# Weights stored in DRAM as the tiles that the kernel loads, in a two-layer hybrid trunk

**Profile.** How to read it: one execution, slowest core, us unless ns; L and a number is a source line. 1 busy time by engine, 2 the same in 40 slices (tenths; PEclk the granted TensorE clock), 3 DMA queues, 4 the chain that set the end, 5 groups by cost and what they waited for, 6 DMA issues and landing times.

```text
span 1626.3 us, 22748 instructions
## 1 busy us (share of the span) xinstructions
PE 1546.5 (95%) x8636; PEld 1311.1 (81%) x8636; DVE 1302.4 (80%) x1455; ACT 1101.7 (68%) x1299; POOL 30.5 (2%) x37
## 2 busy tenths in 40 slices
PE   7999999999999997999999988999998999898998
PEld 7999869999899984788888766888666788666786
DVE  4887745554688774789888999988999989999986
ACT  4775343333567523677777978878888778888785
POOL 3000000000000003000000000000000000000000
PEclk9999999999999998999999999999999999999999
DMA  9555356555455539699999999999999999999990
GB/s 261 179 162 181 105 185 195 185 186 182 138 174 159 179 112 381 252 357 356 362 346 351 371 371 374 392 359 357 367 375 372 392 356 344 382 364 383 390 362 26
DMA packets 231400, 460.55 MB, mean 283 GB/s; under 512 B 7434, under 2 KB 79478, under 8 KB 231286
## 3 DMA queue, kind: packets, MB, share of 16 engines
q1 hardware_dynamic: 230262, 457.22, 79.1%
q0 software_dynamic: 832, 1.74, 0.7%
q10 hardware_dynamic: 192, 0.08, 0.0%
HBM read 457.96 MB, written 1.05 MB: 282 GB/s over the span
## 4 chain that ended last, share of the span: by engine, by line
PE 71%; DVE 20%; ACT 6%; DMA 2%; issue 2%; ACTq 0%; SPq 0%; DVEq 0%
DVE w_lo L583 13%; PE bank L996 11%; PE bank L997 11%; PE bank L1000 11%; PE bank L739 8%; PE bank L740 8%; PE bank L741 8%; PE bank L784 3%; ACT w_hi L577 2%; PE bank L974 2%; DMA ring<-in_w_in 2%; PE bank L977 2%; PE bank L1031 1%; DVE w_lo L543 1%; ACT w_hi L535 1%
## 5 line engine op out<-in xcount | busy, mean ns | idle before, releaser
L583 DVE TENSOR_TENSOR w_lo<-arena,w_hi 128x1024 fp32r<-128x1024 f32 x486 | 574.0, 1220 | 54.6 <-ACT w_hi L577 46.7
L577 ACT ACTIVATE w_hi<-arena 128x1024 fp32r<-128x1024 f32 x492 | 503.9, 1056 | 114.1 <-PE bank L1000 88.6
L543 DVE TENSOR_TENSOR w_lo<-ring,w_hi 128x2048 fp32r<-128x2048 f32 x89 | 203.7, 2290 | 153.2 <-ACT w_hi L535 152.1
L739 PE MATMUL bank<-h_hi,w_hi 128*128 128x256 f32 x992 | 284.4, 287 | 4.3 <-DVE w_lo L543 2.6
L740 PE MATMUL bank<-h_lo,w_hi 128*128 128x256 f32 x992 | 282.1, 284 | 0.0
L741 PE MATMUL bank<-h_hi,w_lo 128*128 128x256 f32 x992 | 282.0, 284 | 0.0
L535 ACT ACTIVATE w_hi<-ring 128x2048 fp32r<-128x2048 f32 x89 | 170.2, 1914 | 123.1 <-PE bank L741 80.8
L583 DVE TENSOR_TENSOR w_lo<-ring,w_hi 128x1024 fp32r<-128x1024 f32 x180 | 213.3, 1220 | 19.4 <-ACT w_hi L577 16.9
L996 PE MATMUL bank<-w_hi,h_hi 128*128 128x512 f32 x560 | 224.2, 400 | 2.0 <-DVE h_lo L1912 2.0
L997 PE MATMUL bank<-w_hi,h_lo 128*128 128x512 f32 x560 | 218.8, 391 | 0.0
L577 ACT ACTIVATE w_hi<-ring 128x1024 fp32r<-128x1024 f32 x180 | 185.3, 1056 | 34.1 <-PE bank L1000 31.4
(11 more groups left out here) (281 smaller groups left out, 2111.6 us busy)
## 6 DMA issues: line engine op xcount, KB each, us to landing
arena<-in_moe_w SPq DMA_DIRECT2D x246, 1024.0 KB, 7.0
ring<-in_moe_w SPq DMA_DIRECT2D x90, 1024.0 KB, 6.9
ring<-in_ffn_w SPq DMA_DIRECT2D x33, 1024.0 KB, 5.3
ring<-in_w_gate SPq DMA_DIRECT2D x32, 1024.0 KB, 5.3
ring<-in_w_in SPq DMA_DIRECT2D x16, 1024.0 KB, 6.4
ring<-in_w_branch SPq DMA_DIRECT2D x8, 1024.0 KB, 4.9
ring<-in_w_out SPq DMA_DIRECT2D x8, 1024.0 KB, 4.9
x_tok<-in_x SPq DMA_DIRECT2D x2, 512.0 KB, 4.1
```

The lines of the kernel that those rows point to most:

```text
L543: nc.vector.tensor_tensor(w_lo[:, m % LO, :], raw, w_hi[:, m % HI, :].bitcast(F32), ALU.subtract)\
L577: nc.scalar.activation(half_hi[:, m % AHEAD, :], raw_of(n)[:, HALF * (m % 2):HALF * (m % 2) + HALF], ACT.Copy)\
L583: eng.tensor_tensor(half_lo[:, m % AHEAD, :], raw_of(m // 2)[:, HALF * (m % 2):HALF * (m % 2) + HALF], half_hi[:, m % AHEAD, :].bitcast(F3 ...
L739: pe.matmul(out_, a[0], b[0], start=start, stop=False)
```

**Old kernel.**

- time, median of 3 runs: 1627.55 us (1626.26 to 1627.86)
- the profiled execution: 1627.98 us, its span 1626.3 us
- granted TensorE clock, mean: 0.981
- PE / DVE / ACT busy: 95% / 80% / 68% of the span
- DMA packets: 231,400, 460.55 MB, 231,286 of them under 8 KB
- queue of the weights (q1): 457.22 MB, 79.1% of 16 engines' span

**Reference program.**

```python
h = rmsnorm(x, norm1_g[l])
proj = h @ w_in[l]                                   # 1024 x 2048
# four mixers of 256 columns: pooling, differential attention, convolution, spatial gating
br = jnp.einsum('bsic,icd->bsid', br, w_branch[l])   # 4 x 256 x 1024
gates = jax.nn.sigmoid(h @ w_gate[l] + b_gate[l])    # 1024 x 4096
x = x + jnp.sum(gates * br, axis=2) @ w_out[l]       # 1024 x 1024
h2 = rmsnorm(x, norm2_g[l])
# l == 0:  x = x + (silu(h2 @ w1) * (h2 @ w3)) @ w2              w1, w3: 1024 x 2816
# l == 1:  x = x + sum over 8 experts of gates[:, e] * swiglu_e  w1, w3: 1024 x 3584 each
```

**Modification.** The launch, outside the measured time, reorders the ten large weights with `in_tiles`: each tile that one load brings becomes a contiguous 1 MB block of 128 rows, one for a partition, each 8 KB long. The kernel's load then takes one block by its indices, with 8 KB in one piece for every partition. The values that arrive in each slot, their order, the waits and the instructions of the compute engines are the same. Loads of the small parameters and of x are untouched.

```diff
         def drams(key):
             kind = key[0]
             if kind == "in":
                 _, l, w = key
-                return w_in[l].rearrange("(k p) c -> p k c", p=P)[:, :, IN_COL[w]:IN_COL[w] + US]
+                return w_in[l, 0, IN_COL[w] // US]
             if kind == "gate":
                 _, l, g = key
-                return w_gate[l].rearrange("(k p) c -> p k c", p=P)[:, :, US * g:US * g + US]
+                return w_gate[l, 0, g]
...
         def expert_drams(key, expert):
             kind, i, j = key
             e, s = divmod(i, S_MOE)
-            w = {"h1": moe_w1, "h3": moe_w3, "w2": moe_w2}[kind][0]
             at = bass.ds(expert(e), 1) if e else slice(0, 1)
             if kind == "w2":
-                rows = MU * s + 2 * P * j
-                return w[at, rows:rows + 2 * P, :].rearrange("o (k p) d -> p (o k) d", p=P)
-            rows = D // 2 * j
-            return w[at, rows:rows + D // 2, MU * s:MU * s + MU].rearrange("o (k p) f -> p (o k) f", p=P)
+                return moe_w2[0, at, 2 * s + j, 0].rearrange("o p c -> p (o c)")
+            return {"h1": moe_w1, "h3": moe_w3}[kind][0, at, j, s].rearrange("o p c -> p (o c)")
...
-                src = drams(plan.units[n][0])
-                sp.dma_start(ring[:, n % SLOTS, :].rearrange("p (k c) -> p k c", k=src.shape[1]), src)\
-                    .then_inc(loaded[n % SLOTS], 16)
+                sp.dma_start(ring[:, n % SLOTS, :], drams(plan.units[n][0])).then_inc(loaded[n % SLOTS], 16)
...
-                src = expert_drams(key, expert)
-                sp.dma_start(raw_of(n).rearrange("p (k c) -> p k c", k=src.shape[1]), src).then_inc(raw_loaded[j], 16)
+                sp.dma_start(raw_of(n), expert_drams(key, expert)).then_inc(raw_loaded[j], 16)
...
+TILES = {"w_in": (D, US), "w_gate": (D, US), "w_branch": (US, D), "w_out": (US, D), "ffn_w1": (D, US), "ffn_w3": (D, US),
+         "ffn_w2": (US, D), "moe_w1": (D // 2, MU), "moe_w3": (D // 2, MU), "moe_w2": (2 * P, D)}
+
+
+def in_tiles(a, rows, cols):
+
+    lead, (r, c) = a.shape[:-2], a.shape[-2:]
+    n = len(lead)
+    a = a.reshape(*lead, r // rows, rows // P, P, c // cols, cols)
+    a = a.transpose(*range(n), n, n + 3, n + 2, n + 1, n + 4)
+    return a.reshape(*lead, r // rows, c // cols, P, rows // P * cols)
...
-        a = np.ascontiguousarray(inputs[name])
+        a = np.ascontiguousarray(in_tiles(inputs[name], *TILES[name]) if name in TILES else inputs[name])
```

More of the change, by code:

```diff
@@ L590, in drams @@
                 _, l, w = key
-                return w_in[l].rearrange("(k p) c -> p k c", p=P)[:, :, IN_COL[w]:IN_COL[w] + US]
+                return w_in[l, 0, IN_COL[w] // US]
             if kind == "gate":
                 _, l, g = key
-                return w_gate[l].rearrange("(k p) c -> p k c", p=P)[:, :, US * g:US * g + US]
+                return w_gate[l, 0, g]
             if kind == "branch":
                 _, l, i = key
-                return w_branch[l, i].rearrange("(k p) d -> p k d", p=P)
+                return w_branch[l, i, 0, 0]
             if kind == "out":
                 _, l, u = key
-                return w_out[l, US * u:US * u + US, :].rearrange("(k p) d -> p k d", p=P)
+                return w_out[l, u, 0]
             _, which, s = key
-            w = {"h1": ffn_w1, "h3": ffn_w3, "w2": ffn_w2}[kind][0]
             if kind == "w2":
-                return w[US * s:US * s + US, :].rearrange("(k p) d -> p k d", p=P)
-            return w[:, US * s:US * s + US].rearrange("(k p) f -> p k f", p=P)
+                return ffn_w2[0, s, 0]
+            return {"h1": ffn_w1, "h3": ffn_w3}[kind][0, 0, s]
         def expert_drams(key, expert):
```

**Predicted.** The prediction took PE (71% of the chain) and DVE (20%) as the bound, with weight loads mattering only at the start: 1627.55 - 4.4 - 1 = 1622.1 us, taken as 1622.0, between 1613 and 1628.

**Outcome.** About level: a run takes 0.49% less time than it did.

With the weights in tiles the kernel takes 1618.7 us (median of 5 runs, 1616.53 to 1619.86), against 1626.26 us for the kernel before in the same comparison: 7.6 us less by the medians, ratio 0.9951 with a 95% interval of 0.9936 to 0.9966. The profiled execution has a span of 1617.2 us, where the one before had 1626.3. It lies inside the predicted range, 3.3 us under the predicted time. The prediction started from a median of 1627.55 us and forecast a gain of 5.5 us.

The account below looks back on a forecast made before the run.

Parts of the forecast that it names:

- the steady stream gains nothing: Through most of the kernel: DMA has 2% of the chain, so a faster transfer only waits longer for its slot.
- the start is bound by w_in loads: Start: the chain rests on w_in loads from 1.74 for 7.21 us and from 18.64 for 19.14 us.
- 38 matmuls missing between 20 and 50 us: Start, TensorE: against 86 per 10 us, 38 matmuls missing at 0.116 us, 4.4 us, slow clock after the gap included.
- an earlier first load: Start of the kernel: the first load may land about 1 us sooner.
- the start is all that is left: Whole kernel: outside the stream only the start can gain, 4.4 and 1 us from 1627.55 us.
- the slack of the steady stream: Expert loads: one lands 7.0 us after issue, while eleven buffers at about 2.74 us each give it 30 us.
- the slow stretch at 40 to 50 us: Start, TensorE: only 54 matmuls started there against 86 from 20 to 30 us; counted within the 4.4 us.
- The strongest way to the other side: Expert stage: 8 KB pieces at 330 GB/s, 352 MB in 1,067 us instead of 920, kernel about 1,775 us; slower 0.10.

**Why the prediction was right, and where it was short.**

**The main cause.** The layout made the kernel 7.6 us faster (1618.7 against 1626.26 us), in two places and not by a quicker stream. One is the start, where w_in loads had to share the DMA engines with small loads: with w_in alone in tiles the kernel took 1623.54 us against 1626.98, and the first w_out product started at 192.0 us instead of 196.3, just as with the whole change. The other is what all other weights give, mostly at the entry to the experts: with all but w_in in tiles it took 1622.35 us, though its first w_out product was no earlier (196.6 us). In the profiles the whole change is 5.6 us ahead at the last w_out product and 9.7 us at the second group of products that gather tokens for the experts. There the first expert product starts sooner, and TensorE runs the next 5 us at a granted clock of 1.00 instead of 0.66. That this goes with the experts' weights in long pieces is shown by eight profiles; by what wait it does is open.

**That the steady stream gains nothing: right.** The prediction read from the chain (2% DMA) and from SyncE's 740.0 us of waiting for emptied buffers that a faster load there only waits longer. It now waits 764.4 us. Once the experts run, the profiles gain nothing more: the second group of gathers (713.5 us before) comes 9.7 us sooner, the last gather product (1450.7 us before) 9.1, and so does the end.

**That the start is bound by w_in loads, and its size: right, somewhat large.** The prediction counted 38 matmuls missing between 20 and 50 us, 4.4 us, and about 1 us for an earlier first load. Measured were 4.3 us at the first w_out product of the profiles, and 3.4 us of time with w_in alone in tiles. The parts differ: 20 of the 38 matmuls came back (2.3 us), since the counts of the three ten-microsecond stretches are now 86, 71 and 83. The other 2.0 us lie before 20 us. There the first product on a split weight started 0.4 us sooner (13.82 us instead of 14.21; the prediction had about 1 us for the earlier load, without a row for it), and the products ran from the first on at a mean of 302 ns instead of 438, the pace of the faster clock level instead of the slower. With w_in alone in tiles the parts were nearer to the forecast: 31 of the 38 matmuls came back, and 7 more lay before 20 us. Part of the gap stays because some small loads now come later: the wait for the last of the attention's parameters grew from 6.3 to 8.9 us.

**Why the loads are sooner: mainly the share, not the speed of the piece.** With every weight in short pieces and only 0.9 MB of small loads held back until the seventh weight load had landed, TensorE had no gap from 20 to 50 us (258 matmuls instead of 220), and the kernel took 1621.65 us against 1627.44. In that setting the layout brings the first w_out product forward by only 0.8 us. From 16 to 30 us the weights' queue had 35.4% of the engines' time before and 40.6% after, but carried 1.61 and 2.27 MB in it: each share of time brings more bytes. The Trainium skill, in "DMA: Bandwidth & Descriptors", section on queues, rings and completion order, says that each DMA engine goes round its queues packet by packet. Longer turns of the weights' queue would fit that, but no run here tests it: in these 14 us it moved 1,640 packets beside 537 of the small loads' queue before, and 306 beside 377 after.

**That the start is all that is left: wrong.** The prediction put the sum at 4.4 + 1 = 5.4 us and stopped there. This step failed because it carried the slack of the steady stream, 30 us over eleven buffers, to the first expert loads, which have none. They are issued behind the last w_out loads, 18 to 19 us ahead of the end of those products, and ScalarE must split the first three of them before it begins the norm. Before, it was free 1.1 us after the norm's input was ready; now it is free in time, and in the profiles the distance grows there from 5.6 to 7.1 us, of which 6.6 are left at the first gather product. One cause is the spacing of the loads: it split one every 2.71 us before, at 387 GB/s, and now one every 2.49 us, at 421 GB/s. The larger one is when the first tile lands, 8.4 us before the start of the last w_out product and now 9.9. The layout of the experts' weights is not needed for that: with w_in alone in tiles the first expert tile landed 1.0 us quicker than before, and ScalarE was free in time with loads 2.7 us apart; with all but w_in in tiles they came 2.49 us apart, and it was free 0.1 us late. The Trainium skill, in "DMA: Bandwidth & Descriptors", section on bandwidth, gives 341 GB/s for a load of 1 MB and 425 for one of 16 MB, issued from GpSimd; the back-to-back loads of SyncE come near the second figure here, and only with long pieces.

**The clock, which the prediction counted once.** It saw the slow stretch at 40 to 50 us. There was a second at the entry to the experts, behind the first gather product, and it is worth more than the norm. With the experts' weights in short pieces the first expert product came 8.7 to 9.1 us behind the first gather product, and TensorE then started 14 to 16 matmuls in 5 us at a granted clock of 0.66; with them in tiles it came after 7.3 to 8.1 us, and 21 to 24 started at 1.00. From the first to the second group of gathers that makes 66.3 to 66.6 us against 63.2 to 64.1. Each range holds four profiles, with w_in in tiles or not and with the small loads held back or not, so it is no chance of one execution. What delays the first expert product is not shown. In the four with short pieces the DMA engines were busy with expert loads until 4.5 to 5 us behind the first gather product, in the other four until about 2 us; that the one holds up the other is a guess.

**What was luck.** The forecast gain of 5.5 us was all to come from the start, which gave 3.4 us of time with w_in alone in tiles. The 4.6 us of the other weights stood in the sum as nothing. The start was sized somewhat large and the rest left out, so the errors cancel in part, and the time lies nearer to the forecast than the account of it does.

**That longer pieces might be slower: did not occur.** The strongest way to the other side had them served at 330 GB/s and the kernel near 1,775 us. The experts' stretch from 1000 to 1300 us moved 373 GB/s before and 374 after, at a DMA share of 1.01 and 0.97. The 330 GB/s were also read the wrong way: they were worked out from the dense stage, whose pieces are 1 and 4 KB, while the experts with 2 and 4 KB reached 373 GB/s at 1.01. So the rows before, if anything, pointed to the shorter pieces as the slower ones.

**What to carry to other kernels.**

A DMA share near 100% and a bandwidth near the mean need do not say whether a faster transfer pays (here the share was 1.01, and the stretch gained nothing): look for the loads that have no buffers ahead of them, at the start and where one stage's ring is emptied and the next stage's first tiles are due before an engine may go on. Where two queues compete, look at the length of the pieces: here 8 KB pieces brought the weights' queue 2.27 MB in 14 us and 1 KB pieces 1.61 MB. Moving the small loads that nobody needs yet gave much of the gain (5.8 us, where new layouts for ten weights gave 7.6 us), and needed no change to the data. A load may only be moved once its own consumer has been looked up: holding back sgu_w, the spatial gating's weights, as well cost all of it (1628.62 us).

**What was not expected of the hardware.**

- SyncE's own time to issue loads depends on the pieces. The first eight expert loads took it 16.99 us in pieces of 2 KB and 4.81 us in pieces of 8 KB, while the DMA engines had a queue of work. The timeline of SyncE shows it, before and after:

```profile
609.25 16.99 SPq L666 DMA_DIRECT2D arena<-in_moe_w  x8
```

```profile
603.00 4.81 SPq L660 DMA_DIRECT2D arena<-in_moe_w  x8
```

- Short pieces cost little for a single stream: a load of w_gate, in a stage where the DMA engines are half idle (a share of 0.54 before and 0.50 after), lands after a median of 5.3 us (1 KB pieces) or 4.8 us (8 KB), and back-to-back expert loads go at 387 GB/s (2 KB) or 421 (8 KB).
- GpSimd's loads take DMA time out of proportion to their bytes: in the 14 us from 16 us on, 1.27 MB of them took 61.3% of the engines' time, and 1.61 MB of weights in 1 KB pieces took 35.4%.
